# Expert rows of a routed feed-forward stage: bounded gather, scatter in token order, plain loads at the end

## The chip, the cores and the metric

One core of one Trainium2 chip runs the whole program. The metric is device time in microseconds of one execution. Engines: PE (TensorE) multiplies matrices, DVE (VectorE), ACT (ScalarE) and POOL (GpSimd) work on rows, SP (SyncE) only issues DMAs. ACT and POOL issue DMAs too. All DMAs of the core share 16 DMA engines.

## The reference, cut to what matters

Two blocks follow one another on 256 tokens of width 1024, all in float32. The first (attention, convolution, pooling and gated feed-forward) and the mixers of the second are not touched by the change. The change is in the routed feed-forward of the second block, which runs twice: on 512 tokens in layer 0, on 256 tokens in layer 1.

```
def hier_moe(xf, ...):                      # xf: (T, 1024), T = 512 then 256
    ...                                     # router: each token gets 2 of 32 experts and 2 gates
    xb = x_pad[row_tok].reshape(n_blocks, MOE_BLOCK, D)        # rows of each expert's tokens
    def expert_block(args):
        xblk, e = args
        return (jax.nn.silu(xblk @ w1[e]) * (xblk @ w3[e])) @ w2[e]   # 1024 -> 512 -> 1024
    yb = lax.map(expert_block, (xb, block_exp)).reshape(R, D)
    out = jnp.zeros((T + 1, D), yb.dtype).at[row_tok].add(yb * row_gate[:, None])
    return out[:T]
```

So 2 x 512 = 1024 rows are computed in layer 0 and 2 x 256 = 512 rows in layer 1, and each of the 32 experts needs w1, w3 and w2 of 2 MB each, whatever the number of its rows.

## The kernel before, in words

`moe(m)`, written once for each engine, is the stage for layer m. Each expert owns one block of 64 slots (`BLK`), so a stage has 32 blocks and 2048 slots, of which 1024 (m = 0) or 512 (m = 1) hold a token. The slots of a block are filled from the first on. Extra blocks follow for experts with more than 64 rows, under `If(used > 0)`; in the profiled execution no extra block ran (64 gathers in all, 32 in each stage). I call w1 and w3 over the first half of the 1024 input columns the first up half, over the second half the second up half; each is two panels of 1 MB. w2 is two more panels, the down panels. Six panel buffers (`RAW_UP`) are refilled by SP (L554), each as soon as PE has counted it done (`expert_done`).

The order of the work on each engine, for block b of the loop:

- PE, `block_of(b)` (L993): first up half of b; wait until the rows of block b+1 have been gathered (`xg_landed`, L970); second up half of b (L934 and L936); transposes of the rows of b+1 (L927), which count `xgt_ready`; down product of block b-1 (L952); transposes of the hidden rows of b (L944). In the blocks written outside the loop (1, 2, 3, 30, 31) the wait for the gathered rows stands only before the transposes (L958).
- DVE: copies the result of block b-1 from PSUM to `ysb` (L2015), which counts `y_copied`, and then forms the hidden rows of b (L1558, L1560).
- ACT: copies and tanh for b, then two DMAs that store the 64 result rows of block b-1 (two halves of 512 columns, 128 KB each, L1413) to `y_dram` in slot order; they count `y_stored`.
- POOL, `gather(b)` (L2179): wait until the rows of block b-2 have been transposed; copy the column of 64 token numbers (L2174); `pool.drain()` (L2175); indirect DMA of 64 rows of 4 KB from `h_dram` to `xg` (L2176). Nothing else is in POOL's order, so gather b+2 goes out right after the transposes of block b.

A slot without a token has token number 0 in the table, so it gathers row 0, and its result row is stored as well. The table is a product on PE (L918) that DVE copies out (L1993). At the end of a stage POOL waits for all stores and issues two indirect DMAs for each tile of 128 tokens (L2203): they fetch the two result rows of each token by `slot_id`; ACT (L1459) and DVE (L2050 to L2054) weight and add them. `y_dram` behind slot 2048 is filled once, early in the first block, by a 4 MB copy of other data in DRAM (L1316), so that it holds finite numbers.

Of the kernel before, what the change touches and what calls it, by code (L numbers as in the profile page):

```python
# [30 lines left out]
P = 128  # L31
# [49 lines left out]
def const_table():  # L81

    cols, at = [], {}

    def put(name, a):
        a = np.asarray(a, np.float32).reshape(P, -1)
        at[name] = (sum(c.shape[1] for c in cols), a.shape[1])
        cols.append(a)

    i = np.arange(P)  # L90
    put("ident", np.eye(P))
    put("tri", i[:, None] < i[None, :])
    put("iota", np.broadcast_to(i, (P, P)))
    put("tokid", i[:, None] + P * np.arange(4)[None, :])
    w = 2 * np.pi * (np.outer(i, i) % P) / P
    put("dft_c", np.cos(w))
    put("dft_ns", -np.sin(w))
    t = np.arange(SEQ)
    freq = (np.float32(10000.0) ** (-np.arange(16, dtype=np.float32) / np.float32(16))).astype(np.float32)
    pos = np.stack([t // 64, t % 64], -1).astype(np.float32)  # L100
    ang = (pos[:, :, None] * freq).astype(np.float32).astype(np.float64)
    for name, f in (("cos", np.cos), ("sin", np.sin)):
        put(name, f(ang).reshape(2, P, 32).transpose(1, 0, 2))
    at["resident"] = (0, sum(c.shape[1] for c in cols))
# [12 lines left out]
    return np.ascontiguousarray(np.concatenate(cols, 1)), at  # L117


def build(nc, A, out):  # L120
# [7 lines left out]
    y_dram = nc.dram_tensor("expert_rows", (BLOCKS[0] * BLK, D), F32, kind="Internal").ap()  # L128
# [3 lines left out]
    with ExitStack() as ctx:  # L132
# [29 lines left out]
        slot_id = sb("slot_of_token", [P, 4, 2], U32)  # L162
        gates = sb("gates", [P, 2, 4])
        table = sb("token_of_slot", [P, BLOCKS[0]], U32)
        table_col = sb("token_of_slot_col", [P, 2], U32)
        extra_id = sb("extra_expert", [P, EXTRA[0]], I32)
# [251 lines left out]
        extra_filled = sem("extra_rows_filled")  # L418
# [66 lines left out]
        def _(sp):  # L485
# [57 lines left out]
            def moe(m):  # L543
# [49 lines left out]
                used = sp.value_load(extra_used[0:1, 0:1], min_val=0, max_val=EXTRA[m])  # L593
# [23 lines left out]
        def _(pe):  # L617
# [276 lines left out]
            def moe(m):  # L894
# [22 lines left out]
                for i in range(2 * nt):  # L917
                    mm = pe.matmul(ps[0:BLK, 2, 0:nb], r_onehot[:, i, :], r_blk[:, i, 0:nb], start=i == 0, stop=i == 2 * nt - 1)  # L918
# [95 lines left out]
                used = pe.value_load(extra_used[0:1, 0:1], min_val=0, max_val=EXTRA[m])  # L1014
# [98 lines left out]
        def _(act):  # L1113
# [199 lines left out]
            for l in range(DEPTH):  # L1313
                norm(4 * l)
                if l == 1:
                    act.dma_start(y_dram[EXPERTS * BLK:, :], A["w_out"][0][0:EXTRA[0] * BLK, :]).then_inc(extra_filled, 16)  # L1316
# [51 lines left out]
            def moe(m):  # L1368
# [36 lines left out]
                def out_rows(row0, par):  # L1405

                    return [(y_dram[bass.ds(row0, BLK), half * BANK:(half + 1) * BANK], ysb[BLK * half:BLK * half + BLK, par, :])
                            for half in range(2)]

                def store(b, par):  # L1410
                    act.wait_ge(y_copied, b0 + b + 1)
                    for dst, src in out_rows(b * BLK, par):
                        act.dma_start(dst, src).then_inc(y_stored[par], 16)  # L1413

                def block_of(b, par, last=False, stored=True):
# [4 lines left out]
                    if stored:  # L1420
                        store(b - 1, 1 - par)

                rows_T(0, 0)
                block_of(0, 0, stored=False)
# [6 lines left out]
                store(EXPERTS - 1, 1)  # L1431

                act.wait_ge(extra_filled, 16)
                used = act.value_load(extra_used[0:1, 0:1], min_val=0, max_val=EXTRA[m])
                with act.If(used > 0):
                    with act.Fori(0, EXTRA[m]) as i:
# [7 lines left out]
                        act.wait_ge(ex_y[m], i + 1)  # L1444
                        for dst, src in out_rows((i + EXPERTS) * BLK, 0):
                            act.dma_start(dst, src).then_inc(ex_stored[m], 16)
# [9 lines left out]
                for t in range(nt):  # L1456
                    act.wait_ge(yg_landed[t], 32 * (m + 1))
# [72 lines left out]
        def _(dve):  # L1530
# [337 lines left out]
            def moe(m):  # L1868
# [88 lines left out]
                for kk in range(2):  # L1957
                    dve.tensor_copy(r_sli[:, kk, 0:nt], r_sl[:, kk, 0:nt])
                    dve.tensor_copy(slot_id[:, 0:nt, kk], r_sl[:, kk, 0:nt])
# [10 lines left out]
                for kk in range(2):  # L1970
                    for t in range(nt):
# [3 lines left out]
                                          k("tokid")[:, t:t + 1], ALU.is_equal, ALU.mult)  # L1975
# [15 lines left out]
                dve.tensor_copy(extra_used[0:1, 0:1], incl[0:1, EXPERTS - 1:EXPERTS])  # L1991
                dve.wait_ge(tps_ready, m + 1)
                dve.tensor_copy(table[0:BLK, 0:nb], ps[0:BLK, 2, 0:nb])  # L1993
# [17 lines left out]
                def out_rows(b, par, done, fresh=False):  # L2011
                    dve.wait_ge(expert_done, MAIN * m + done)
                    if not fresh:
                        dve.wait_ge(y_stored[par], 16 * (b0 + b - par))
# [15 lines left out]
                used = dve.value_load(extra_used[0:1, 0:1], min_val=0, max_val=EXTRA[m])  # L2030
                with dve.If(used > 0):
                    dve.wait_ge(y_stored[0], 16 * (b0 + EXPERTS))
                    with dve.Fori(0, EXTRA[m]) as i:
# [4 lines left out]
                        dve.wait_ge(ex_stored[m], 32 * i + 32)  # L2038
# [127 lines left out]
        def _(pool):  # L2166
            def moe(m):
# [4 lines left out]
                def rows_of(b, par):  # L2172
# [122 lines left out]
```

## Time and profile before

| | us |
|---|---|
| median of 3 runs (lowest, highest) | 2905.9 (2905.66, 2909.65) |
| the profiled execution | 2905.86 |
| its span, first to last instruction | 2904.0 |
| first stage of experts, from the first gather to the last result | 1483.7 to 2027.8 |
| second stage of experts | 2337.9 to 2881.3 |
| PE busy over the span | 2310.4 (80%) |
| POOL busy over the span | 117.8 (4%) |

In the page's 40 slices, each 72.6 us long, the DMA digits read 9 in slices 22 to 28 and 34 to 39, which lie in the two stages of experts, with 396 to 404 GB/s moved in nearly all of them. Busy time says that an engine worked, not that it set the time; the waits and the chain say what ended last.

### The profile page before, as it was taken

What the parts mean: (1) busy time and instruction counts of PE and PEld (TensorE: products, weight loads), DVE (VectorE), ACT (ScalarE), POOL (GpSimd) and SP (SyncE); (2) the same over time, 40 slices, a digit from 0 to 9 for tenths busy, and PEclk for the clock granted to TensorE, in tenths of its full rate; (3) what the DMA queues carried; (4) which work ended last, traced back from release to release, by engine and by line L of the source; (5) the groups of instructions that cost most, each with busy time, mean ns of one, the idle gap of its engine ahead of it and who ended that gap; (6) DMA issues with size and microseconds to landing.
All of it is one profiled execution on the core that took longest, in us unless ns stands there. A gap on an engine that the chain in (4) does not pass through costs nothing.

```text
span 2904.0 us, 35200 instructions
## 1 busy us (share of the span) xinstructions
PE 2310.4 (80%) x13750; PEld 1590.7 (55%) x13750; DVE 1070.7 (37%) x1570; ACT 686.9 (24%) x876; POOL 117.8 (4%) x209
## 2 busy tenths in 40 slices
PE   5998679979987699699558777877369668888885
PEld 5888478878885688587523333332355523333332
DVE  4555545555556355723420100010668410000011
ACT  3334433333335233321101000100335200000100
POOL 0001000000010000000000000000100000000000
PEclk9999789989998799899669999999679788998898
DMA  7775137757752287422149999999420269999997
GB/s 260 261 238 173 56 118 266 253 190 266 262 169 88 104 288 259 139 78 94 73 161 401 399 396 400 402 400 404 179 71 1 87 258 397 401 399 401 401 402 303
DMA packets 242628, 718.82 MB, mean 248 GB/s; under 512 B 17040, under 2 KB 156560, under 8 KB 189072
## 3 DMA queue, kind: packets, MB, share of 16 engines
q1 hardware_dynamic: 213584, 642.82, 59.7%
q10 hardware_dynamic: 19952, 48.45, 4.6%
q0 software_dynamic: 8976, 25.90, 3.0%
q8 instruction: 87, 1.43, 0.2%
q14 instruction: 29, 0.24, 0.0%
HBM read 693.70 MB, written 25.26 MB: 248 GB/s over the span
## 4 chain that ended last, share of the span: by engine, by line
PE 55%; DMA 26%; DVE 9%; issue 4%; DVEq 2%; ACT 2%; SPq 1%; ACTq 0%; POOL 0%; POOLq 0%
DMA raw<-in_w 24%; PE ps L620 13%; PE ps L621 12%; PE ps L622 12%; PE ps L934 10%; PE ps L655 2%; PE ps L634 1%; SPq L554 1%; PE ps L936 1%; PE ps L1071 1%; DVE t_lo L1537 1%; PE ps L1086 1%; DMA raw<-in_ffn_w_up 1%; DVE work L1601 1%; DMA work<-expert_rows,slot_of_token 1%
## 5 line engine op out<-in xcount | busy, mean ns | idle before, releaser
L1537 DVE TENSOR_TENSOR w_lo<-raw,w_hi 128x2048 fp32r<-128x2048 f32 x180 | 411.4, 2290 | 445.1 <-ACT w_hi L1128 445.1
L620 PE MATMUL ps<-t_hi,w_hi 128*128 128x256 f32 (+1 forms) x1568 | 456.4, 291 | 8.7 <-DVE t_lo L1537 8.6
L621 PE MATMUL ps<-t_lo,w_hi 128*128 128x256 f32 (+1 forms) x1568 | 454.1, 290 | 0.0
L622 PE MATMUL ps<-t_hi,w_lo 128*128 128x256 f32 (+1 forms) x1568 | 451.1, 288 | 0.0
L1128 ACT CAST w_hi<-raw 128x2048 fp32r<-128x2048 f32 x180 | 342.1, 1903 | 447.5 <-PE ps L622 428.5
L934 PE MATMUL ps<-raw,work 128*64 128x512 f32 x528 | 308.8, 742 | 167.0 <-DMA raw<-in_w 165.6
L2015 DVE COPY work<-ps 128x512 f32<-128x512 f32 x64 | 44.3, 692 | 932.6 <-PE ps L952 932.6
L620 PE MATMUL ps<-w_hi,t_hi 128*128 128x256 f32 (+1 forms) x1088 | 349.8, 322 | 15.3 <-DVE t_lo L1537 12.4
L622 PE MATMUL ps<-w_hi,t_lo 128*128 128x256 f32 (+1 forms) x1088 | 351.1, 323 | 0.0
L621 PE MATMUL ps<-w_lo,t_hi 128*128 128x256 f32 (+1 forms) x1088 | 351.0, 323 | 0.0
L620 PEld LDWEIGHTS ps<-t_hi,w_hi 128*128 128x128 f32 x1568 | 296.6, 189 | 30.4 <-issue 13.2
L936 PE MATMUL ps<-raw,work 128*64 128x512 f32 x528 | 310.5, 745 | 0.0
L622 PEld LDWEIGHTS ps<-t_hi,w_lo 128*128 128x128 f32 x1568 | 297.6, 190 | 4.6
L621 PEld LDWEIGHTS ps<-t_lo,w_hi 128*128 128x128 f32 x1568 | 296.1, 189 | 5.6
L934 PEld LDWEIGHTS ps<-raw,work 128*64 128x64 f32 x528 | 82.7, 167 | 371.0 <-issue 369.2
L934 PE MATMUL ps<-work 128*64 128x512 f32 x496 | 228.9, 605 | 31.9 <-DMA work<-in_w 31.9
L936 PE MATMUL ps<-work 128*64 128x512 f32 x496 | 229.4, 606 | 0.0
L620 PEld LDWEIGHTS ps<-w_hi,t_hi 128*128 128x128 f32 x1088 | 211.2, 194 | 31.7 <-DVE t_lo L1537 13.5
L952 PE MATMUL ps<-raw,work 128*64 128x512 f32 x992 | 226.7, 598 | 0.2 <-DMA raw<-in_w 0.2
L622 PEld LDWEIGHTS ps<-w_hi,t_lo 128*128 128x128 f32 x1088 | 209.5, 193 | 14.1
L621 PEld LDWEIGHTS ps<-w_lo,t_hi 128*128 128x128 f32 x1088 | 209.3, 192 | 13.5
L1394 ACT COPY work<-ps 128x512 f32<-128x512 f32 x64 | 37.5, 586 | 712.2 <-PE ps L936 712.2
(280 smaller groups left out, 2159.1 us busy)
## 6 DMA issues: line engine op xcount, KB each, us to landing
raw<-in_w SPq DMA_DIRECT2D x256, 1024.0 KB, 11.3
work<-in_w SPq DMA_DIRECT2D x128, 1024.0 KB, 10.7
work<-in_w_mod SPq DMA_DIRECT2D x32, 1536.0 KB, 6.5
raw<-in_ffn_w_gate SPq DMA_DIRECT2D x44, 1024.0 KB, 8.8
raw<-in_ffn_w_up SPq DMA_DIRECT2D x44, 1024.0 KB, 10.3
raw<-in_ffn_w_down SPq DMA_DIRECT2D x44, 1024.0 KB, 4.9
raw<-in_w_in SPq DMA_DIRECT2D x18, 1024.0 KB, 5.5
expert_rows<-work ACTq DMA_DIRECT2D x128, 128.0 KB, 7.2
```

The source lines that it names most:

```text
L554: sp.dma_start(expert_raw(m, x).rearrange("p (a n) -> p a n", a=1), src).then_inc(expert_landed[x], 16)
L620: pe.matmul(dst, a[0], b[0], start=start, stop=False)
L621: pe.matmul(dst, a[0], b[1], start=False, stop=False)
L622: return pe.matmul(dst, a[1], b[0], start=False, stop=stop)
L655: mm = pe.matmul(ps[32 * q:32 * q + 32, bank + a // BANK, 0:n], cond[:, kk, :], mod_raw[:, q * MOD_Q + a:q * MOD_Q + a + n], start=True, s ...
L934: first = pe.matmul(ps[0:BLK, 2 + par, :], xT[:, par, kk * BLK:(kk + 1) * BLK], w1[:, j * BANK:(j + 1) * BANK], start=kk == 0, stop=kk == ...
L936: mm = pe.matmul(ps[BLK:P, 2 + par, :], xT[:, par, kk * BLK:(kk + 1) * BLK], w3[:, j * BANK:(j + 1) * BANK], start=kk == 0, stop=kk == KD - 1)
L952: mm = pe.matmul(ps[BLK * half:BLK * half + BLK, 6 + par, :], am[:, par, c * BLK:(c + 1) * BLK], w2[:, j * D + half * BANK:j * D + (half + ...
L1128: act.copy(slot(j)[0], src).then_inc(w_hi_ready, 1)
L1394: act.copy(gusb[:, par, :], ps[:, 2 + par, :]).then_inc(gu_ready, 1)
L1537: return dve.tensor_tensor(dst, src, hi.bitcast(F32), ALU.subtract)
L2015: dve.tensor_copy(ysb[:, par, :], ps[:, 6 + par, :]).then_inc(y_copied, 1)
```

## The change

- The gather gets `bounds_check` with `oob_is_err=False`: a slot without a token now holds a number beyond the bound and is left out of the transfer.
- The stores by ACT go. POOL scatters instead: `scatter(b)` waits for `y_copied` of block b and for the scatter before, copies a column of 128 row numbers, drains, and issues one indirect DMA of 128 rows of 2 KB (64 rows, two halves) to `y_dram`, again with a bound. `y_dram` is now in token order: four rows of 512 floats a token (two experts, two halves).
- POOL's order becomes gather(2i), scatter(2i-2), gather(2i+1), scatter(2i-1). So scatter(b-1) stands ahead of gather(b+2).
- At the end of a stage ACT loads each tile of 128 tokens with one plain DMA of 128 rows of 8 KB; `slot_id` and POOL's eight (or four) indirect loads go. In stage m = 0 ACT issues these loads ahead of its norm rows and two weight splits.
- The table carries `2 * token + choice`, and its product is made twice, for both halves of the partitions. DVE makes row numbers and token numbers from it.
- The fill of `y_dram` and its semaphore go.

```diff
-    put("tokid", i[:, None] + P * np.arange(4)[None, :])
+    put("tokid", 2 * (i[:, None] + P * (np.arange(8) % 4)[None, :]) + (np.arange(8) // 4)[None, :] - 4096)
+    put("halfid", 8192 + (i >= BLK))
...
-    y_dram = nc.dram_tensor("expert_rows", (BLOCKS[0] * BLK, D), F32, kind="Internal").ap()
+    y_dram = nc.dram_tensor("expert_rows", (4 * P * 4, BANK), F32, kind="Internal").ap()
...
                 mm.then_inc(pos_ready, 1)
                 pe.wait_ge(onehot_ready, m + 1)
                 for i in range(2 * nt):
-                    mm = pe.matmul(ps[0:BLK, 2, 0:nb], r_onehot[:, i, :], r_blk[:, i, 0:nb], start=i == 0, stop=i == 2 * nt - 1)
+                    for half in range(2):
+                        mm = pe.matmul(ps[BLK * half:BLK * half + BLK, 2, 0:nb], r_onehot[:, i, :], r_blk[:, i, 0:nb],
+                                       start=i == 0, stop=i == 2 * nt - 1)
                 mm.then_inc(tps_ready, 1)
                 pe.wait_ge(table_ready, m + 1)
 
...
-                if l == 1:
-                    act.dma_start(y_dram[EXPERTS * BLK:, :], A["w_out"][0][0:EXTRA[0] * BLK, :]).then_inc(extra_filled, 16)
...
-                def store(b, par):
-                    act.wait_ge(y_copied, b0 + b + 1)
-                    for dst, src in out_rows(b * BLK, par):
-                        act.dma_start(dst, src).then_inc(y_stored[par], 16)
...
+                act.wait_ge(expert_done, MAIN * (m + 1))
+                for par in range(2):
+                    act.wait_ge(y_stored[par], 8 * (b0 + EXPERTS))
+                for t in range(nt):
+                    act.dma_start(yg[t].rearrange("p c n -> p (c n)"),
+                                  y_dram.rearrange("(r c) n -> r (c n)", c=4)[t * P:(t + 1) * P, :]).then_inc(yg_landed[t], 16)
                 if m == 0:
-                    act.wait_ge(expert_done, MAIN)
                     act.wait_ge(mod_stored, 64 * 4)
                     norm_rows(10)
...
-                dve.tensor_copy(table[0:BLK, 0:nb], ps[0:BLK, 2, 0:nb])
+                dve.tensor_scalar(rows_table[:, 0:nb], ps[:, 2, 0:nb], 2.0, k("halfid"), ALU.mult, ALU.add)
+                dve.drain()
+                dve.tensor_scalar(table[0:BLK, 0:nb], rows_table[0:BLK, 0:nb], 2, None, ALU.logical_shift_right)
                 dve.drain().then_inc(table_ready, 1)
...
                 pool.wait_ge(table_ready, m + 1)
                 pool.wait_ge(h_stored, 64 if m == 0 else 96)
 
-                def rows_of(b, par):
+                def rows_in(b, par):
 
                     pool.tensor_copy(table_col[0:BLK, par:par + 1], table[0:BLK, bass.ds(b, 1)])
                     pool.drain()
                     return pool.indirect_dma_start(out=xg[0:BLK, par, :], out_offset=None, in_=h_dram,
-                                                   in_offset=bass.IndirectOffsetOnAxis(ap=table_col[0:BLK, par:par + 1], axis=0))
+                                                   in_offset=bass.IndirectOffsetOnAxis(ap=table_col[0:BLK, par:par + 1], axis=0),
+                                                   bounds_check=nt * P - 1, oob_is_err=False)
+
+                def rows_out(b, par):
+
+                    pool.tensor_copy(rows_col[:, par:par + 1], rows_table[:, bass.ds(b, 1)])
+                    pool.drain()
+                    return pool.indirect_dma_start(out=y_dram, in_=ysb[:, par, :], in_offset=None,
+                                                   out_offset=bass.IndirectOffsetOnAxis(ap=rows_col[:, par:par + 1], axis=0),
+                                                   bounds_check=4 * nt * P - 1, oob_is_err=False)
 
                 def gather(b, par, first=False):
                     if not first:
                         pool.wait_ge(xgt_ready, b0 + b - 1)
-                    rows_of(b, par).then_inc(xg_landed[m][par], 16)
+                    rows_in(b, par).then_inc(xg_landed[m][par], 16)
+
+                def scatter(b, par, first=False):
+                    pool.wait_ge(y_copied, b0 + b + 1)
+                    if not first:
+                        pool.wait_ge(y_stored[1 - par], 8 * (b0 + b + par))
+                    rows_out(b, par).then_inc(y_stored[par], 16)
 
                 gather(0, 0, True)
                 gather(1, 1, True)
-                with pool.Fori(1, EXPERTS // 2) as i:
+                gather(2, 0)
+                scatter(0, 0, first=m == 0)
+                gather(3, 1)
+                scatter(1, 1)
+                with pool.Fori(2, EXPERTS // 2) as i:
                     gather(2 * i, 0)
+                    scatter(2 * i - 2, 0)
                     gather(2 * i + 1, 1)
-                used = pool.value_load(extra_used[0:1, 0:1], min_val=0, max_val=EXTRA[m])
+                    scatter(2 * i - 1, 1)
+                scatter(EXPERTS - 2, 0)
+                scatter(EXPERTS - 1, 1)
+                used = pool.value_load(extra_used[0:1, m:m + 1], min_val=0, max_val=EXTRA[m])
                 with pool.If(used > 0):
                     pool.wait_ge(xgt_ready, b0 + EXPERTS)
+                    for par in range(2):
+                        pool.wait_ge(y_stored[par], 8 * (b0 + EXPERTS))
                     with pool.Fori(0, EXTRA[m]) as i:
-                        rows_of(i + EXPERTS, 0).then_inc(ex_gathered[m], 16)
-                        pool.wait_ge(ex_stored[m], 32 * i + 32)
+                        rows_in(i + EXPERTS, 0).then_inc(ex_gathered[m], 16)
+                        pool.wait_ge(ex_y[m], i + 1)
+                        rows_out(i + EXPERTS, 0).then_inc(ex_stored[m], 16)
+                        pool.wait_ge(ex_stored[m], 16 * i + 16)
                     pool.drain()
                 with pool.Else():
                     pool.drain()
-
-                for par in range(2):
-                    pool.wait_ge(y_stored[par], 16 * (b0 + EXPERTS))
-                for t in range(nt):
-                    for kk in range(2):
-                        pool.indirect_dma_start(out=yg[t][:, kk, :], out_offset=None, in_=y_dram,
-                                                in_offset=bass.IndirectOffsetOnAxis(ap=slot_id[:, t, kk:kk + 1], axis=0)
-                                                ).then_inc(yg_landed[t], 16)
 
             def spread_glu(l):
 
```

## Rows read from the trace of the kernel before

**Rows 1.** The page's chain that ended last, by line.
```profile
DMA raw<-in_w 24%; PE ps L620 13%; PE ps L621 12%; PE ps L622 12%; PE ps L934 10%; PE ps L655 2%; PE ps L634 1%; SPq L554 1%; PE ps L936 1%; PE ps L1071 1%; DVE t_lo L1537 1%; PE ps L1086 1%; DMA raw<-in_ffn_w_up 1%; DVE work L1601 1%; DMA work<-expert_rows,slot_of_token 1%
```
**Rows 2.** Waits of PE, 1500 to 2030 us: total, times, longest.
```profile
PE ps L934 <- DMA raw<-in_w: 84.9, 30, 3.5
```
**Rows 3.** Stretches: length, busy of five engines, granted clock, DMA share, GB/s.
```profile
1570.00:1980.00 410.00, 323.80 (x1442) 126.36 (x1440) 36.84 (x72) 37.35 (x72) 26.12 (x48) 0.95 1.02 399
...
1727.10:1731.00 3.90, 3.90 (x19) 1.54 (x20) 0.00 (x0) 0.20 (x1) 0.00 (x0) 1.00 1.03 427
...
2802.60:2808.00 5.40, 5.40 (x18) 1.85 (x18) 0.00 (x0) 0.05 (x1) 0.00 (x0) 0.68 1.02 426
```
**Rows 4.** Timeline of one block: start, length, engine, line, idle before.
```profile
2795.68 0.69 DVE L2015 COPY work<-ps 128x512 f32<-128x512 f32 x1 [15.10 <-PE ps L952]
...
2802.56 0.61 PE L934 MATMUL ps<-raw,work 128*64 128x512 f32 x1 [2.76 <-DMA raw<-in_w]
...
2807.84 1.09 PE L927 MATMUL ps<-consts,work 64*128 64x64 f32 x8
...
2809.11 0.18 POOL L2174 COPY token_of_slot_col<-token_of_slot 64x1 uint32 x1 [15.07 <-PE ps L927]
...
2810.12 0.92 POOL L2176 DMA_INDIRECT work<-router_rows,token_of_slot_col  x1 [0.84 <-issue]
...
2812.66 0.69 DVE L2015 COPY work<-ps 128x512 f32<-128x512 f32 x1 [15.07 <-PE ps L952]
```
**Rows 5.** DVE timeline, copies of blocks 0, 29 and 31, first stage.
```profile
1511.79 0.69 DVE L2015 COPY work<-ps 128x512 f32<-128x512 f32 x1 [10.39 <-PE ps L952]
...
2007.08 0.69 DVE L2015 COPY work<-ps 128x512 f32<-128x512 f32 x1 [13.66 <-PE ps L952]
...
2027.07 0.69 DVE L2015 COPY work<-ps 128x512 f32<-128x512 f32 x1 [3.76 <-PE ps L952]
```
**Rows 6.** POOL timeline: gathers 0 and 1, first stage; 3 and 4, second.
```profile
1483.70 0.96 POOL L2176 DMA_INDIRECT work<-router_rows,token_of_slot_col  x1 [6.19 <-issue]
...
1488.43 0.92 POOL L2176 DMA_INDIRECT work<-router_rows,token_of_slot_col  x1 [3.57 <-issue]
...
2354.12 0.91 POOL L2176 DMA_INDIRECT work<-router_rows,token_of_slot_col  x1 [0.82 <-issue]
...
2363.05 0.92 POOL L2176 DMA_INDIRECT work<-router_rows,token_of_slot_col  x1 [0.95 <-issue]
```
**Rows 7.** Line L2176, windows 1483.5:1484 and 2354:2355: issue to landing.
```profile
DMA to landing us min/median/max: 3.9/3.9/3.9
...
DMA to landing us min/median/max: 8.2/8.2/8.2
```
**Rows 8.** L2176 in 1700:1990, 2337.5:2338.5; L1413 in 1700:1990, 2024:2030, 2880:2885.
```profile
DMA to landing us min/median/max: 7.4/7.7/8.1
...
DMA to landing us min/median/max: 3.5/3.5/3.5
...
DMA to landing us min/median/max: 6.8/7.6/8.1
...
DMA to landing us min/median/max: 5.7/5.7/5.8
...
DMA to landing us min/median/max: 2.3/2.3/2.4
```
**Rows 9.** Timeline, end of the second stage.
```profile
2884.99 0.94 POOL L2203 DMA_INDIRECT work<-expert_rows,slot_of_token  x1 [57.04 <-DMA expert_rows<-work]
...
2891.76 1.15 ACT L1459 ACTIVATE work<-work,gates 128x1024 f32<-128x1024 f32 x1 [15.85 <-DMA work<-expert_rows,slot_of_token]
```
**Rows 10.** The page's DMA issues: a plain 1 MB load, median to landing.
```profile
raw<-in_ffn_w_down SPq DMA_DIRECT2D x44, 1024.0 KB, 4.9
```
**Rows 11.** Waits of PE, 600 to 760 us, around the fill: its longest.
```profile
PE ps L634 <- DVE work L1603: 15.2, 1, 15.2
```
**Rows 12.** Timeline, the table's product in the first stage.
```profile
1473.21 1.94 PE L918 MATMUL ps<-work 128*64 128x48 f32 x16 [11.44 <-DVEq L1976]
```

More of the change, by code:

```diff
@@ L161, in build @@
         rt = sb("rstd_error", [P, 64])
-        slot_id = sb("slot_of_token", [P, 4, 2], U32)
         gates = sb("gates", [P, 2, 4])
@@ L165, in build @@
         table_col = sb("token_of_slot_col", [P, 2], U32)
+        rows_table = sb("row_of_slot", [P, BLOCKS[0]], U32)
+        rows_col = sb("row_of_slot_col", [P, 2], U32)
         extra_id = sb("extra_expert", [P, EXTRA[0]], I32)
@@ L417, in build @@
         y1_ready = sem("first_expert_weighted")
-        extra_filled = sem("extra_rows_filled")
         combined = sem("tile_combined")
@@ L592, in moe @@
                 sp.wait_ge(table_ready, m + 1)
-                used = sp.value_load(extra_used[0:1, 0:1], min_val=0, max_val=EXTRA[m])
+                used = sp.value_load(extra_used[0:1, m:m + 1], min_val=0, max_val=EXTRA[m])
                 with sp.If(used > 0):
@@ L1012, in moe @@
                 down_of(EXPERTS - 1, 1, EXPERTS - 1)
-                used = pe.value_load(extra_used[0:1, 0:1], min_val=0, max_val=EXTRA[m])
+                used = pe.value_load(extra_used[0:1, m:m + 1], min_val=0, max_val=EXTRA[m])
                 with pe.If(used > 0):
@@ L1403, in tanh, with block_of @@
                                    scale=0.5).then_inc(mtanh_ready, 1)
-                def out_rows(row0, par):
-                    return [(y_dram[bass.ds(row0, BLK), half * BANK:(half + 1) * BANK], ysb[BLK * half:BLK * half + BLK, par, :])
-                            for half in range(2)]
-                def store(b, par):
-                    act.wait_ge(y_copied, b0 + b + 1)
-                    for dst, src in out_rows(b * BLK, par):
-                        act.dma_start(dst, src).then_inc(y_stored[par], 16)
-                def block_of(b, par, last=False, stored=True):
+                def block_of(b, par, last=False):
                     up_copy(b, par)
@@ L1419, in block_of @@
                     tanh(b, par)
-                    if stored:
-                        store(b - 1, 1 - par)
                 rows_T(0, 0)
-                block_of(0, 0, stored=False)
+                block_of(0, 0)
                 block_of(1, 1)
@@ L1430, in moe @@
                 block_of(EXPERTS - 1, 1, last=True)
-                store(EXPERTS - 1, 1)
-                act.wait_ge(extra_filled, 16)
-                used = act.value_load(extra_used[0:1, 0:1], min_val=0, max_val=EXTRA[m])
+                used = act.value_load(extra_used[0:1, m:m + 1], min_val=0, max_val=EXTRA[m])
                 with act.If(used > 0):
@@ L1443, in moe @@
                                        scale=0.5).then_inc(ex_tanh[m], 1)
-                        act.wait_ge(ex_y[m], i + 1)
-                        for dst, src in out_rows((i + EXPERTS) * BLK, 0):
-                            act.dma_start(dst, src).then_inc(ex_stored[m], 16)
+                    act.wait_ge(ex_stored[m], 16 * EXTRA[m])
                     act.drain()
@@ L1456, in moe @@
                 for t in range(nt):
-                    act.wait_ge(yg_landed[t], 32 * (m + 1))
+                    act.wait_ge(yg_landed[t], 16 * (m + 1))
                     y1 = yg[t][:, 0, :]
@@ L1958, in moe @@
                     dve.tensor_copy(r_sli[:, kk, 0:nt], r_sl[:, kk, 0:nt])
-                    dve.tensor_copy(slot_id[:, 0:nt, kk], r_sl[:, kk, 0:nt])
                 dve.drain()
@@ L1974, in moe @@
                         dve.tensor_scalar(r_blk[:, i, 0:nb], iota[:, 0:nb], r_blkf[:, kk, t:t + 1],
-                                          k("tokid")[:, t:t + 1], ALU.is_equal, ALU.mult)
+                                          k("tokid")[:, 4 * kk + t:4 * kk + t + 1], ALU.is_equal, ALU.mult)
                 dve.drain().then_inc(onehot_ready, 1)
@@ L1990, in moe @@
                 dve.tensor_copy(extra_id[:, 0:nx], r_exid[:, 0:nx])
-                dve.tensor_copy(extra_used[0:1, 0:1], incl[0:1, EXPERTS - 1:EXPERTS])
+                dve.tensor_copy(extra_used[0:1, m:m + 1], incl[0:1, EXPERTS - 1:EXPERTS])
                 dve.wait_ge(tps_ready, m + 1)
-                dve.tensor_copy(table[0:BLK, 0:nb], ps[0:BLK, 2, 0:nb])
+                dve.tensor_scalar(rows_table[:, 0:nb], ps[:, 2, 0:nb], 2.0, k("halfid"), ALU.mult, ALU.add)
+                dve.drain()
+                dve.tensor_scalar(table[0:BLK, 0:nb], rows_table[0:BLK, 0:nb], 2, None, ALU.logical_shift_right)
                 dve.drain().then_inc(table_ready, 1)
@@ L2013, in out_rows @@
                     if not fresh:
-                        dve.wait_ge(y_stored[par], 16 * (b0 + b - par))
+                        dve.wait_ge(y_stored[par], 8 * (b0 + b - par))
                     dve.tensor_copy(ysb[:, par, :], ps[:, 6 + par, :]).then_inc(y_copied, 1)
@@ L2028, in moe @@
                 out_rows(EXPERTS - 1, 1, MAIN)
-                used = dve.value_load(extra_used[0:1, 0:1], min_val=0, max_val=EXTRA[m])
+                used = dve.value_load(extra_used[0:1, m:m + 1], min_val=0, max_val=EXTRA[m])
                 with dve.If(used > 0):
-                    dve.wait_ge(y_stored[0], 16 * (b0 + EXPERTS))
+                    dve.wait_ge(y_stored[0], 8 * (b0 + EXPERTS))
                     with dve.Fori(0, EXTRA[m]) as i:
@@ L2037, in moe @@
                         dve.tensor_copy(ysb[:, 0, :], ps[:, 6, :]).then_inc(ex_y[m], 1)
-                        dve.wait_ge(ex_stored[m], 32 * i + 32)
+                        dve.wait_ge(ex_stored[m], 16 * i + 16)
                     dve.drain()
```

## The prediction

> **What bounds the kernel now.** I read the chain of waits first, then the waits of PE in one stage of experts, then one block of that stage in the timeline. The largest piece of the chain is not an engine but the landing of weight panels, 24% of the span [rows 1]. The waits say where: in the first stage PE's second up half waits for a panel 30 times, 84.9 us in all [rows 2]. In the same stretch the DMA engines are busy all the time and move 399 GB/s [rows 3]. So a block costs what its bytes cost. In the timeline one block takes 2812.66 - 2795.68 = 16.98 us, and from block 0 to block 29 it is (2007.08 - 1511.79) / 29 = 17.08 us [rows 4, 5]. The second stage keeps the same pace. POOL and ACT are idle for most of it; nothing waits for them. The question is whether the change lets the bytes go on setting the pace.
>
> **Bytes.** A block moves 17 us x 399 GB/s = 6.8 MB: 6.3 MB of weights, 64 x 4 KB = 0.26 MB gathered and the same stored. Half of the 2048 slots are used in the first stage, a quarter in the second. Skipping the others takes 0.26 MB or 0.39 MB a block, 0.65 or 0.98 us at 399 GB/s, in 32 blocks each 21 + 31 = 52 us. That is the most that the skipping can give, and it is paid out only while DMA sets the pace.
>
> **The new order on POOL.** This is the step that decides. Call t the end of DVE's copy of block b-1 (2796.37 in the timeline). Today gather b+2 goes out after the transposes of b, some 4 us before t, and is needed more than a block later. Now scatter b-1 stands ahead of it on POOL and waits for t. PE needs the rows of b+2 in block b+1, ahead of the second up half, and that half starts at t + 6.2 (2802.56) [rows 4]. So gather b+2 must be issued after t and landed by t + 6.2, or PE stands still with its weights in place. Behind PE stand the down product of b, hence the copy of b, hence scatter b and gather b+3: a loop, one turn a block. Its length:
>
> - hand-over to POOL 0.18 (2808.93 to 2809.11), copy of the column and drain until the DMA is issued 1.01 [rows 4]. The copy has 128 partitions now; I take the same time;
> - then the drain of gather b+2. It stands behind the scatter's DMA. Gather 0 was issued at 1483.70 and landed 3.9 later, at 1487.6; gather 1 had nothing to wait for but its copy and drain, and was issued at 1488.43, 0.8 after that landing. Gather 3 of the second stage was issued at 2354.12, landed at 2362.3, and gather 4 was issued at 2363.05, 0.7 after it [rows 6, 7]. Idle 3.57 in one case, 0.95 in the other, 0.84 where nothing is in flight [rows 4]: the drain ends when the indirect DMA before it has landed. I take it that this holds for a scatter too;
> - so: landing of the scatter. No row shows one. Bounds from the stores: 2.3 with empty queues, 5.7 with a few panels in flight, 7.6 under full load [rows 8]. During this wait the panels freed by the down product and the first up half are in flight, not all six. I take 6.8;
> - 0.8 from that landing to the gather's issue;
> - landing of the gather: 3.5 with empty queues, 7.7 under full load [rows 8]. PE has stopped by then, only two panels are left, and they run out during it. I take 5.0, nearer to the low end. That half or more of the rows are skipped I count at nothing;
> - hand-over to PE 0.18, and from the second up half to the end of DVE's next copy 2813.35 - 2802.56 = 10.8 [rows 4].
>
> That last term has the slow clock in it. In 2802.6 to 2808.0 the granted clock was 0.68, with a part at 1.2 GHz; in 1727.1 to 1731.0 it was 1.00, which is 2.4 GHz, and the half was done 1.5 us sooner [rows 3]. PE would now idle some 11 us ahead of that half, more than the 2.76 of today [rows 4], so I keep 10.8; at full clock it is 9.3.
>
> Sum: 0.18 + 1.01 + 6.8 + 0.8 + 5.0 + 0.18 + 10.8 = 24.8 us a block, against 16.4 or 16.0 that the bytes would need. DMA is then idle for a third of the time, so this loop sets the pace and the saved bytes are worth nothing.
>
> From block 0 to block 29 there are 29 turns. Three of them (gathers 3, 4 and 31, whose blocks stand outside the loop) wait only at the transposes, after the half of 5.3 us (2802.56 to 2807.84) [rows 4]; they take 19.5. A stage: 26 x 24.8 + 3 x 19.5 = 703.3, today 495.3 [rows 5], so +208, twice +416. The loop's own bounds: scatter 5.7 to 7.6, gather 3.5 to 7.7, last term 9.3 to 10.8 give turns of 20.7 and 28.3, by the same count +185 and +617 for both stages.
>
> A page has a price for both landings. The Trainium skill (DMA: Bandwidth & Descriptors, Anatomy of one DMA) gives a DMA issued by POOL about 2.0 us and bytes / 436 GB/s, 2.3 us for 131 KB. With it twice the turn would be 17.6 us and the whole change about 2900 us. The trace disagrees: the page's 2.6 us for 256 KB stands against 3.5 with empty queues and 7.7 under the panels [rows 8].
>
> **The other edits.**
> - After block 29 there are no more gathers. Today 20.0 us go by until the copy of block 31 [rows 5], some of it waits for panels; now all panels are in place: two up halves at 3.9 and the down work come to about 18. -2 a stage, -4.
> - End of a stage. Today from the first indirect load at 2884.99 to ACT's first weighting 6.8 us [rows 9]. A plain 1 MB load lands in 4.9 [rows 10], with its issue some 5.3: -1.5. In the first stage panels compete with either form, and the norm rows and two splits that now stand behind ACT's four loads end before the first rows have been weighted today; the same -1.5. Together -3; bounds 0 and -8.
> - The fill of 4 MB: around it no wait of PE is for a DMA, the longest is for DVE [rows 11]. 0.
> - The table: eight products become sixteen, 1.94 us more on PE in the first stage [rows 12], half of it in the second, beside DVE's steps for the extra blocks, which run about twice as long as the product does now; on DVE one short step more and two copies fewer. 0 to 1; if that cover were gone, 3.
> - ACT loses two store issues a block, in time where it waits anyway: 0.
> - The first gather waits 6.19 us after its copy, not 0.84 [rows 4, 6]; a first scatter may pay such a sum once: 0 to 5, I take 2.
>
> Sum against the profiled execution: 2905.9 + 416 - 4 - 3 + 2 = 3317 us; the median of the runs shown is the same 2905.9. I say 3315; own range 3090 to 3510.
>
> **The rivals.**
> - *The drain doesn't wait for the scatter, only for gathers.* They write SBUF, the scatter writes DRAM, and every case in the trace is a gather. Then the gather goes out at t + 0.18 + 1.01 + 0.92 + 1.01 = t + 3.1 [rows 4], lands under load in 7.0, and the turn is 3.1 + 7.0 + 0.18 + 10.8 = 21.1: +201 in both stages, 3100 us. Against it: six pairs of gathers over the two stages behave like the two that are shown, and the drain is one instruction with no operand.
> - *Both landings are short*, because the panels are in flight less and fewer rows move: 2.3 and 3.5 [rows 8]. The turn is 18.8, +66, so 2967 us; at full clock besides 17.3, about 2900. Against it: 5.7 in the rows with only a few panels in flight.
> - *Faster: the loop fits.* If the drain doesn't wait for the scatter and PE keeps its full clock, the turn is 3.1 + L + 0.18 + 9.3, below 17.0 for a landing L under 4.4 us. Then DMA still sets the pace and the bytes pay: 2906 - 52 - 5 = 2849 us. For it: fewer rows a transfer, and the gathers with empty queues at 3.5 to 3.9. Against it: with DMA setting the pace the queues are full, and there every gather of 1700 to 1990 us took at least 7.4 [rows 8]. The mechanism undercuts itself.
> - *The skipping saves no time* (slots are passed over but cost as much) and the loop fits as above: 2901 us, which is no change.
>
> **How the numbers follow.** Forecast 0.62, no wait for the scatter 0.20, short landings 0.08, faster 0.06, no change 0.02, and 0.02 for something slower still. The range runs from below the first rival to the forecast with one landing at its upper bound (7.7 for the gather gives 27.5 a turn, which I cut a little): 3030 to 3440. Faster by over 0.2% 0.07, within 0.2% 0.02, slower 0.91; 0.2%, 6 us, is about what a measurement here can tell from no change.
>
> **What the profile after would show.** DVE's copies of results 24 to 25 us apart in both stages; on POOL, the gather's idle before its DMA no longer 0.84 but 6 to 7, ending 0.8 after the scatter's landing; PE's second up half waiting for the gather, about 10 us a block, with no wait for panels left in the stages; DMA share near 0.7 and GB/s near 270 there. An idle of 1 us before each gather with copies 21 us apart would be the first rival. Copies 16 to 16.5 us apart, with PE waiting for panels, would prove me wrong on the sign.

## The result, and the profile after

The changed kernel takes 3304.9 us (median of 4 runs, 3302.4 to 3309.3) against 2907.8 us for the kernel before (median of 4, 2905.7 to 2916.0): ratio 1.136, 95% interval 1.133 to 1.139. The profiled execution of after took 3309.3 us with a span of 3307.4 us, 403.4 us more than the span of before. Forecast: 3315 us, range 3030 to 3440.

From the profile page of after: the busy shares, the DMA digits of the 40 slices, and the chain by line, which answers to [rows 1].

```profile
PE 2346.7 (71%) x13774; PEld 1592.4 (48%) x13774; DVE 1070.8 (32%) x1568; ACT 686.4 (21%) x876; POOL 185.7 (6%) x325
...
DMA  7764177476517742218667667675101876766665
...
PE ps L621 11%; PE ps L622 11%; PE ps L623 11%; DMA work<-router_rows,token_of_slot_col 8%; PE ps L937 8%; PE ps L955 6%; POOLq L2166 2%; PE ps L930 2%; PE ps L656 1%; DVE work L2006 1%; PE ps L635 1%; DMA expert_rows<-work,row_of_slot_col 1%; PE ps L1074 1%; PE ps L1089 1%; DVE t_lo L1527 1%
```

The reader is to see what is missing. In the chain of before the landing of weight panels held 24%; here it has no line, and in its place stand the landing of gathered rows and POOL's drain (L2166). The DMA digits of the expert stages have fallen from 9 to between 5 and 8. The waits of PE over the whole span, longest first (total, times, longest), answer to [rows 2]:

```profile
PE ps L937 <- DMA work<-router_rows,token_of_slot_col: 518.5, 52, 10.9
...
PE ps L930 <- DMA work<-router_rows,token_of_slot_col: 62.3, 8, 12.2
...
PE ps L937 <- DMA raw<-in_w: 2.8, 2, 1.5
```

52 blocks wait ahead of the second up half, 10 us each, and 8 more at the transposes: the blocks inside and outside the loop, as the code has them. Of the waits for panels four short ones are left in the stages, 2.8 us in all for the group shown and 1.8 us for the panels in the other buffers. Stretches of both stages (length, busy of PE, PEld, DVE, ACT, POOL, granted clock, DMA share, GB/s), beside [rows 3]:

```profile
1610.00:2200.00 590.00, 346.86 (x1450) 127.76 (x1447) 36.92 (x73) 37.30 (x72) 56.77 (x96) 0.78 0.67 268
2500.00:3250.00 750.00, 444.18 (x1895) 173.35 (x1896) 76.63 (x193) 54.05 (x103) 71.09 (x121) 0.77 0.65 259
```

The timeline of one block of after, which answers to [rows 4]:

```profile
1759.60 0.69 DVE L2006 COPY work<-ps 128x512 f32<-128x512 f32 x1 [21.91 <-PE ps L955]
...
1760.54 0.18 POOL L2173 COPY row_of_slot_col<-row_of_slot 128x1 uint32 x1 [14.62 <-DVE work L2006]
...
1761.65 1.02 POOL L2175 DMA_INDIRECT expert_rows<-work,row_of_slot_col  x1 [0.93 <-issue]
...
1762.68 0.20 POOL L2165 COPY token_of_slot_col<-token_of_slot 64x1 uint32 x1
...
1768.94 0.97 POOL L2167 DMA_INDIRECT work<-router_rows,token_of_slot_col  x1 [6.07 <-issue]
1773.88 1.08 PE L937 MATMUL ps<-raw,work 128*64 128x512 f32 x1 [10.16 <-DMA work<-router_rows,token_of_slot_col]
...
1778.80 1.09 PE L930 MATMUL ps<-consts,work 64*128 64x64 f32 x8
...
1783.62 0.69 DVE L2006 COPY work<-ps 128x512 f32<-128x512 f32 x1 [22.11 <-PE ps L955]
```

From one copy by DVE to the next it is 24.02 us. In between stand, one behind the other: the scatter's issue, an idle of 6.07 us on POOL behind a drain that stood at 0.84 before, the gather, and PE. In 1600 to 2200 us, from issue to landing (least, median, most), first the scatters (L2175), then the gathers (L2167):

```profile
DMA to landing us min/median/max: 6.1/6.3/6.8
...
DMA to landing us min/median/max: 4.3/4.7/5.4
```

The scatter issued at 1761.65 landed 6.5 us later, at 1768.15, and the gather follows at 1768.94, 0.8 us behind that landing.

Where the 403 us lie, by the starts of DVE's copies of block results: blocks 0 to 29 of the first stage 707.5 us for 495.3 [rows 5], +212.2; of the second 692.5 for 494.8, +197.7; blocks 29 to 31 16.8 for 20.0, twice -3.2; from the last copy of the first stage to the first of the second 337.4 for 338.7, -1.3; from the last copy to the end 21.4 for 23.4, -2.0. The first copy comes at 1515.0, 3.2 us later than before, but the router's first steps already start 3.3 us later there, ahead of everything that the change touches in a stage; in the runs below the first copy comes anywhere from 1508.5 to 1515.0. Sum +403.4. The copies that bound these stretches in after:

```profile
1515.03 0.69 DVE L2006 COPY work<-ps 128x512 f32<-128x512 f32 x1 [10.37 <-PE ps L955]
...
2222.57 0.69 DVE L2006 COPY work<-ps 128x512 f32<-128x512 f32 x1 [20.75 <-PE ps L955]
...
2239.36 0.69 DVE L2006 COPY work<-ps 128x512 f32<-128x512 f32 x1 [3.76 <-PE ps L955]
```

The end of the second stage, which answers to [rows 9]: ACT issues the two plain loads at 3290.32 and weights the first rows 4.8 us later, where it had been 6.8 from the first indirect load.

```profile
3290.32 0.82 ACTq L1439 DMA_DIRECT2D work<-expert_rows  x2
3295.16 1.15 ACT L1449 ACTIVATE work<-work,gates 128x1024 f32<-128x1024 f32 x1 [13.82 <-DMA work<-expert_rows]
```

### The profile page after: what moved, and what is told of

Same layout as the page of the kernel before. It is cut to its first block, busy times and chain, and to the rows that moved or that the text cites. A ratio compares the mean times of both kernels' runs of the same rounds, so it can differ in the third digit from the quotient of the medians.

```text
span 3307.4 us, 35300 instructions
## 1 busy us (share of the span) xinstructions
PE 2346.7 (71%) x13774; PEld 1592.4 (48%) x13774; DVE 1070.8 (32%) x1568; ACT 686.4 (21%) x876; POOL 185.7 (6%) x325
## 4 chain that ended last, share of the span: by engine, by line
PE 55%; issue 18%; DMA 10%; DVE 9%; POOLq 3%; DVEq 2%; ACT 2%; POOL 1%; ACTq 0%; SPq 0%
PE ps L621 11%; PE ps L622 11%; PE ps L623 11%; DMA work<-router_rows,token_of_slot_col 8%; PE ps L937 8%; PE ps L955 6%; POOLq L2166 2%; PE ps L930 2%; PE ps L656 1%; DVE work L2006 1%; PE ps L635 1%; DMA expert_rows<-work,row_of_slot_col 1%; PE ps L1074 1%; PE ps L1089 1%; DVE t_lo L1527 1%
## 5 line engine op out<-in xcount | busy, mean ns | idle before, releaser
L937 PE MATMUL ps<-raw,work 128*64 128x512 f32 x528 | 336.4, 797 | 522.7 <-DMA work<-router_rows,token_of_slot_col 518.5
L937 PEld LDWEIGHTS ps<-raw,work 128*64 128x64 f32 x528 | 91.4, 186 | 752.7 <-issue 751.0
L939 PE MATMUL ps<-raw,work 128*64 128x512 f32 x528 | 337.0, 799 | 0.0
L955 PE MATMUL ps<-raw,work 128*64 128x512 f32 x992 | 239.6, 627 | 0.0
```

Of the source, the lines that this page charges most:

```text
L937: first = pe.matmul(ps[0:BLK, 2 + par, :], xT[:, par, kk * BLK:(kk + 1) * BLK], w1[:, j * BANK:(j + 1) * BANK], start=kk == 0, stop=kk == ...
L939: mm = pe.matmul(ps[BLK:P, 2 + par, :], xT[:, par, kk * BLK:(kk + 1) * BLK], w3[:, j * BANK:(j + 1) * BANK], start=kk == 0, stop=kk == KD - 1)
L955: mm = pe.matmul(ps[BLK * half:BLK * half + BLK, 6 + par, :], am[:, par, c * BLK:(c + 1) * BLK], w2[:, j * D + half * BANK:j * D + (half + ...
```

## The experiments

The theory to be tested: a loop of DVE's copy, scatter, drain, gather and PE sets the pace of the changed kernel, and the drain in it waits for the scatter's landing. The rivals: POOL's indirect stores or bounded transfers are slow as such; the gather would be late without the drain too. A second question is how much the skipped rows are worth once DMA sets the pace.

**Order alone.** The changed kernel, with the gathers two blocks earlier in POOL's order:

```diff
                 gather(2, 0)
-                scatter(0, 0, first=m == 0)
                 gather(3, 1)
-                scatter(1, 1)
-                with pool.Fori(2, EXPERTS // 2) as i:
+                gather(4, 0)
+                scatter(0, 0, first=m == 0)
+                gather(5, 1)
+                scatter(1, 1)
+                with pool.Fori(3, EXPERTS // 2) as i:
                     gather(2 * i, 0)
-                    scatter(2 * i - 2, 0)
+                    scatter(2 * i - 4, 0)
                     gather(2 * i + 1, 1)
-                    scatter(2 * i - 1, 1)
+                    scatter(2 * i - 3, 1)
...
```

> The changed kernel with POOL's order alone altered: gather b+2 goes out ahead of scatter b-2, so no gather stands behind a scatter that waits for the newest result. Theory (the loop copy, scatter, drain, gather, PE sets the pace of the changed kernel): the loop is gone, DMA sets the pace again, and PE waits for weight panels. If the skipped bytes then pay evenly over the 16 DMA engines, a block costs 16.3 us in the first stage and 16.0 in the second, about 2850 us. Rival to that part: used slots lie in the first partitions, whose share of the DMA engines still carries full rows; then the busiest engine saves only some 2% and it is about 2880. Rival to the whole (POOL's indirect stores as such are slow, or bounded DMAs are): stays above 3200.

Measured: 2844.4 us (4 runs) against 2908.5 us for the kernel before (7 runs), ratio 0.978, interval 0.976 to 0.979. So it beats both kernels. Its waits of PE in 1500 to 2000 us, and POOL and DVE in one block:

```profile
PE ps L937 <- DMA raw<-in_w: 63.9, 30, 2.8
PE ps L937 <- DMA work<-in_w: 24.3, 17, 2.4
```

```profile
1707.62 0.18 POOL L2165 COPY token_of_slot_col<-token_of_slot 64x1 uint32 x1 [4.05 <-PE ps L930]
1710.04 0.97 POOL L2167 DMA_INDIRECT work<-router_rows,token_of_slot_col  x1 [2.25 <-issue]
1711.17 0.69 DVE L2006 COPY work<-ps 128x512 f32<-128x512 f32 x1 [12.39 <-PE ps L955]
...
1712.11 0.18 POOL L2173 COPY row_of_slot_col<-row_of_slot 128x1 uint32 x1 [1.10 <-DVE work L2006]
...
1717.88 1.02 POOL L2175 DMA_INDIRECT expert_rows<-work,row_of_slot_col  x1 [5.59 <-issue]
...
1727.24 0.69 DVE L2006 COPY work<-ps 128x512 f32<-128x512 f32 x1 [14.17 <-PE ps L955]
```

PE waits for panels again, a block takes 16.27 us in the first stage and 15.85 in the second (means over 29 blocks), and DMA is busy all the time. POOL still stands in its drains: here 2.25 us ahead of the gather, and 5.59 us ahead of the scatter, until the gather before it has landed (issued at 1710.04, landed 7.0 us later, and the scatter 0.8 behind that). They cost nothing, because no other engine waits for what stands behind them. So 460 us hang on the order alone; indirect stores and bounds are not slow as such.

**One drain.** The order of the changed kernel is kept, scatter b-1 ahead of gather b+2, but both index columns are copied ahead of a single drain:

```diff
...
+                    pool.tensor_copy(rows_col[:, spar:spar + 1], rows_table[:, bass.ds(s, 1)])
+                    pool.tensor_copy(table_col[0:BLK, gpar:gpar + 1], table[0:BLK, bass.ds(g, 1)])
+                    pool.drain()
+                    rows_out(s, spar, copied=True).then_inc(y_stored[spar], 16)
+                    rows_in(g, gpar, copied=True).then_inc(xg_landed[m][gpar], 16)
...
```

> The changed kernel with its order kept (scatter b-1 ahead of gather b+2), but both index columns are copied first, one drain, then both indirect DMAs back to back. Theory (the drain between them waits for the scatter's landing, 6.3 us): the gather goes out 1.3 us after the scatter and not 7.3, its landing under load 5 to 7 us, a turn of 18.5 to 20.5 us and not 24.2; about 3000 to 3060 us. Rival (the gather can't start before the scatter ends in any case, the drain is innocent): a turn of 23 to 24, 3250 us or more.

Measured: 3077.7 us (2 runs), ratio 1.058, interval 1.056 to 1.060. POOL's part of one block, and PE behind it:

```profile
1715.25 1.02 POOL L2177 DMA_INDIRECT expert_rows<-work,row_of_slot_col  x1 [1.03 <-issue]
1716.58 0.95 POOL L2168 DMA_INDIRECT work<-router_rows,token_of_slot_col  x1 [0.31 <-issue]
...
1723.47 1.08 PE L937 MATMUL ps<-raw,work 128*64 128x512 f32 x1 [6.34 <-DMA work<-router_rows,token_of_slot_col]
```

The gather goes out 1.33 us after the scatter and lands in 6.7, later than in the changed kernel (4.7), sooner than in the kernel before (7.7 [rows 8]); a turn takes 20.2 us over a stage, 20.5 inside the loop. That is the upper end of the turns that I expected, yet the time is 18 us above my range: I had turned the 20.5 into too small a time. The drain is what held the gather: 227 of the 397 us. The other 170 are the order itself, with a gather that can't go out before the newest result; the order alone, mended, gives them back with the drains in place.

**Nothing skipped in the gathers**, in the order of the changed kernel (unused slots fetch the last row):

```diff
                 dve.tensor_scalar(table[0:BLK, 0:nb], rows_table[0:BLK, 0:nb], 2, None, ALU.logical_shift_right)
+                dve.drain()
+                dve.tensor_scalar(table[0:BLK, 0:nb], table[0:BLK, 0:nb], nt * P - 1, None, ALU.min)
```

> The changed kernel with its order, in which the gathers skip nothing (unused slots fetch the last row); the scatters still skip. Theory (the loop sets the pace, bytes only enter through one landing): the gather lands some 0.3 to 1 us later, a turn of 24.5 to 25.2 us and not 24.2, 3320 to 3360 us. Rival (skipping saves bytes that set the pace): the turn grows by what the bounded gathers saved where DMA set the pace, 0.7 us in the first stage and 0.9 in the second, all of it from DMA, with PE waiting for panels again.

Measured: 3383.2 us (2 runs), 78 us above the changed kernel, where I expected 15 to 55. PE still waits for gathers and not for panels. The gathers of 1600 to 2200 us land in

```profile
DMA to landing us min/median/max: 5.2/5.6/6.0
```

0.9 us later than with skipping (1.1 in the second stage, medians of 5.8 and 4.7), and PE's half behind the longer pause takes 0.3 us more in the first stage and 0.5 in the second (means over the turns inside the loop). The loop holds, and the rows count in it through a landing; I had sized that too small.

**What the skipped rows are worth.** The kernel before, with bounds on the gathers alone:

```diff
...
-    put("tokid", i[:, None] + P * np.arange(4)[None, :])
+    put("tokid", i[:, None] + P * np.arange(4)[None, :] - 4096)
...
-                dve.tensor_copy(table[0:BLK, 0:nb], ps[0:BLK, 2, 0:nb])
+                dve.tensor_scalar(table[0:BLK, 0:nb], ps[0:BLK, 2, 0:nb], 4096.0, None, ALU.add)
...
+                                                   bounds_check=nt * P - 1, oob_is_err=False)
```

> The kernel before with one part of the change alone: the gathers skip the unused slots; stores, order and final stage as before. POOL's order has no new wait, so DMA keeps the pace. If bytes count: 0.13 MB and 0.20 MB less a block, 0.33 and 0.49 us, 26 us in 64 blocks, 2880 us. If the busiest DMA engine counts (skipped rows lie in the upper partitions of the block, the engines of the lower ones still carry four full rows each): no change, 2906 us.

And the kernel with the gathers ahead, with the slots of a block spread over the partitions (the edit against the kernel with the gathers ahead):

```diff
+    put("slot_at", np.broadcast_to(np.arange(BLK) // 4 + 16 * (np.arange(BLK) % 4), (P, BLK)))
...
-                        dve.tensor_scalar(r_onehot[:, i, :], iota[:, 0:BLK], r_inf[:, kk, t:t + 1], None, ALU.is_equal)
+                        dve.tensor_scalar(r_onehot[:, i, :], k("slot_at"), r_inf[:, kk, t:t + 1], None, ALU.is_equal)
```

> The kernel with the gather ahead, and one constant besides: the slots of a block are laid on partitions in the order 0, 4, 8, ... so that the used ones spread over all shares of the DMA engines. If the busiest engine sets the pace of a block: about 2850 us, some 30 us faster than without the spread. If only the sum of the bytes counts: the same as without the spread.

Measured: bounds alone 2858.7 us (ratio 0.983, interval 0.981 to 0.984), 50 us less than before and not 26; 16.39 and 16.15 us a block. With the spread 2845.0 us (ratio 0.978), the same as without it: where the used slots lie doesn't matter, and the busiest-engine rival falls. But 50 for 26 fits neither theory. Two runs went after it. In the first, the kernel before gathers all 64 rows, the unused ones different rows instead of always row 0:

```diff
...
-                dve.tensor_copy(table[0:BLK, 0:nb], ps[0:BLK, 2, 0:nb])
+                unused = w(R2 + 256, 48)[0:BLK, 0:nb]
+                dve.tensor_scalar(unused, ps[0:BLK, 2, 0:nb], 0.0, k("part")[0:BLK, :], ALU.is_equal, ALU.mult)
...
+                dve.scalar_tensor_tensor(table[0:BLK, 0:nb], ps[0:BLK, 2, 0:nb], 4096.0, unused, ALU.add, ALU.add)
...
+                dve.tensor_scalar(table[0:BLK, 0:nb], table[0:BLK, 0:nb], nt * P - 1, None, ALU.bitwise_and)
```

> The kernel before, nothing skipped, but the unused slots of a block gather different rows (row number = partition) and not all of them row 0. The bounded gathers alone saved 49 us where their bytes are worth 26. Theory (32 to 48 reads of one and the same DRAM row in a transfer are slow): about half of the 49 us comes without skipping anything, 2880 us, a block 0.3 to 0.45 us shorter. Rival (a gathered row of 4 KB costs a DMA engine more than its bytes at 399 GB/s, whichever row it is): no change, 2908 us, 17.06 us a block.

Measured: 2907.6 us (10 runs) against 2907.4 (13 runs), ratio 1.0006, interval 0.9996 to 1.0015. No gain: one row read many times isn't the cause.

In the second, it gathers all 64 rows but only their first half; the kernel leaves out the other half of the columns, so only its time is of use:

```diff
...
-                    return pool.indirect_dma_start(out=xg[0:BLK, par, :], out_offset=None, in_=h_dram,
+                    return pool.indirect_dma_start(out=xg[0:BLK, par, 0:BANK], out_offset=None,
+                                                   in_=h_dram.rearrange("r (c n) -> (r c) n", c=2),
...
```

> The kernel before, all 64 rows of a block gathered, but only the first half of each row (2 KB of 4 KB; the second half of the gathered columns is left out). As many rows and as many bytes less as bounded gathers leave out in the first stage (half). Theory (a gathered row costs a DMA engine by its count, not by its bytes): clearly less is saved than the 0.69 us a block that leaving out half the rows saved there: 0.1 to 0.3 us a block, 2885 to 2900 us. Rival (gathered bytes are dear as bytes): 0.6 to 0.7 us a block in both stages, about 2865 us. By plain bytes at 399 GB/s it would be 0.33 us and 2886 us.

Measured: 2863.0 us (ratio 0.985, interval 0.983 to 0.986), 16.3 us a block in both stages, 0.76 less than before (in a profiled execution that is 5.5 us below the median, so by the median nearer 0.7). My theory falls: it is not the count of rows. Half the bytes of each row are worth what half the rows are (0.76 and 0.69 us for 0.13 MB, where 399 GB/s would give 0.33). The queues of the kernel before in 1600 to 1900 us (packets, MB, share of the 16 engines) show a part of it:

```profile
q1 hardware_dynamic: 15138, 110.23, 92.1%
q0 software_dynamic: 1440, 4.72, 5.3%
q10 hardware_dynamic: 2880, 4.72, 4.2%
```

and those of the kernel with bounds alone:

```profile
q1 hardware_dynamic: 15825, 115.24, 94.5%
q10 hardware_dynamic: 2950, 4.85, 4.3%
q0 software_dynamic: 1520, 2.39, 2.6%
```

The packets of POOL's queue over the whole execution, in the kernel before, with bounds alone and with half rows:

```profile
q0 software_dynamic: 8976, 25.90, 3.0%
...
q0 software_dynamic: 8976, 15.42, 1.8%
...
q0 software_dynamic: 6928, 17.51, 2.0%
```

A skipped row moves no bytes but stays in the count of packets, while half rows make 32 packets less a gather. The two savings are alike all the same, so it isn't the count of packets either.

In the window of 300 us a MB gathered (q0) takes 1.12% of the engines, a MB of weights (q1) 0.84% and a MB stored (q10) 0.89%. By that, half of the gather is 2.65% of 17.1 us, 0.45 us. Besides, the weights' own MB gets cheaper, 0.84% to 0.82%, some 0.3 us a block. Together that is about the measured gain. This is an account of full DMA engines and not a cause; why gathered bytes are dearer, and why the weights' bytes get cheaper without them, is open. Nor is it proportional: in the second stage the next quarter of the rows brought only 0.2 us more.

The stores are the other way round. From block 0 to block 29 of both stages the bounded gathers alone brought 46 us (475.4 and 468.5 for 495.3 and 494.8); the kernel with the gathers ahead, which skips as many bytes of its stores besides, brought 59 us. So the stores' bytes added some 12 us, where 399 GB/s would give 24. They also go through POOL's queue there and no longer through ACT's, and no run separates the two.

## Why the prediction was right

The point forecast was 10 us (0.3%) above the median. The mechanism holds step by step; that the total came out so close is in part luck, because terms that were off cancelled. The means over 24 turns of the first stage (1600 to 2200 us), beside what the prediction took:

| term of a turn, us | predicted | measured |
|---|---|---|
| end of DVE's copy to the scatter's DMA | 1.19 | 1.36 |
| scatter's DMA to gather's DMA (landing, and the drain behind it) | 7.6 | 7.22 |
| gather's DMA to PE's second up half | 5.18 | 4.98 |
| that half, until the transposes start | 5.3 | 5.45 |
| transposes to the end of DVE's next copy | 5.5 | 5.51 |
| turn | 24.8 | 24.5 |

- **The drain.** Read from gathers only, it held for the scatter. The one-drain run shows it by taking it away. The first rival (3100 us) fails on POOL's idle of 6.07 us.
- **The landings under partial load.** Taken as 6.8 and 5.0 between far bounds, measured 6.3 and 4.7. The values were chosen by which panels would be in flight at each issue; nothing in the trace of before gave them.
- **The granted clock.** PE idles 10.2 us ahead of the second up half and then runs at 1.2 GHz for a while: 0.72 granted in 1773.9 to 1778.7, 0.50 (1.2 GHz throughout) in 1798.2 to 1803.0, where it was 0.68 in a comparable half of before [rows 3].
- **The tail and the end of a stage.** -2 a stage behind block 29, measured -3.2; -3 at the ends, measured -3.3. The 2 us for a first scatter did not come: its idle was 0.95.
- **Mis-sized: the three short turns a stage.** Taken as 19.5 us, they took 22.7 and 23.0 on average (24.1, 21.4, 22.7 and 23.5, 20.3, 25.2). In the first of them the gather landed only after 7.6 us, as under full load, and the down product behind PE's wait ran with 0.60 of the clock granted (1532.1 to 1539.1) where it was 1.00 in a turn inside the loop (1778.8 to 1783.6): 7.7 us from the transposes to the end of the copy for 5.5. The first turn of the first stage:

```profile
1524.40 0.96 POOL L2167 DMA_INDIRECT work<-router_rows,token_of_slot_col  x1 [6.26 <-DMA expert_rows<-work,row_of_slot_col]
...
1532.09 1.14 PE L930 MATMUL ps<-consts,work 64*128 64x64 f32 x8 [6.24 <-DMA work<-router_rows,token_of_slot_col]
...
1539.09 0.69 DVE L2006 COPY work<-ps 128x512 f32<-128x512 f32 x1 [22.07 <-PE ps L955]
```

  The 26 turns inside the loop took 24.6 and 24.0 us for 24.8. So the sum of 703.3 against 707.5 and 692.5 hides -5.5 and -21.4 us in these and +9.7 and +10.5 in the short ones. PE's wait stands ahead of the second up half in the loop though only the transposes need the rows; no run moves it.
- **Misread: how early the gather goes out in the kernel before.** The prediction has gather b+2 leave some 4 us ahead of t. The one that leaves 3.2 us ahead of t is gather b+3 (2793.12); gather b+2 left at 2776.14, 20 us ahead, 26 us before PE needs it. The loop doesn't hang on that; the new order gave away more lead than was said. POOL's gathers in the kernel before:

```profile
2776.14 0.92 POOL L2176 DMA_INDIRECT work<-router_rows,token_of_slot_col  x1 [0.84 <-issue]
...
2793.12 0.91 POOL L2176 DMA_INDIRECT work<-router_rows,token_of_slot_col  x1 [0.82 <-issue]
```

- **Mis-sized: the saved bytes.** 52 us in 64 blocks is 47 in the 58 between the copies of blocks 0 and 29, for each of the two transfers half of it; with the order mended both brought (495.3 - 471.7) + (494.8 - 459.6) = 59 us. And the skipped rows shorten the gather's landing by 0.9 us, which I had counted at nothing; with all rows gathered the kernel takes 78 us more. The value of 5.0 for that landing is right by luck: it was meant for a gather of all rows, which took 5.6.
- **The price of a landing.** The Trainium skill (DMA: Bandwidth & Descriptors, Anatomy of one DMA) gives 2.0 us and bytes / 436 GB/s, from which the prediction's estimates of 2.3 us a landing and 2900 us in all were worked out. This case's trace doesn't agree: in 1600 to 2200 us the scatters took at least 6.1 and the gathers 4.3.

The doubled table product cost nothing at all, not even 1.94 us more on PE [rows 12]; see the last section.

## What to carry to other kernels

Where one queue carries both a prefetch and a write-back, let the prefetch go first. Here it stood behind a wait for the newest result, and every turn paid both latencies in a row, 24.5 us for 17, though POOL was busy for 6% of the span. When bytes are saved on a transfer that sets the pace, ask first whether the edit leaves it setting the pace; here the same kernel with the gathers two blocks earlier in POOL's order gained 64 us instead of losing 397. POOL's drain behind an indirect DMA was a wait for its landing: look for idle time between a copy and the DMA that needs it, and compare its end with the landing before.

## What the runs showed of the hardware that I had not expected

- POOL's drain behind an indirect store to DRAM ends only when that store has landed, as it does for a gather; I had assumed it from gathers alone. Idle ahead of the next DMA is 0.8 to 0.9 us with nothing in flight and 6.07 us here; without a drain between them two indirect DMAs go out 1.33 us apart.
- The table's product has twice the instructions, 32 records for 16, writing the two halves of the partitions in turn, and takes as long as before (1.94 us [rows 12]), with 0.50 of the clock granted in both, which is 1.2 GHz:

```profile
1476.42 1.95 PE L920 MATMUL ps<-work 128*64 128x48 f32 x32 [11.31 <-DVEq L1965]
```

- A row that the bound leaves out moves no bytes, but POOL's queue counts as many packets as without the bound (8976 in both kernels).
- A byte fetched by POOL's indirect gather took 1.3 times as much of the DMA engines as one of the 1 MB weight loads (1.12% and 0.84% a MB), and leaving it out saved about twice what 399 GB/s would give. The cause is open.
